# The order of work in the later units and in the beginning, and another split of the expert rows between two engines

## The edit

- `mix_slot` places the steps of units 1 to 3 up to step 20 two picks earlier.
- In units 1 to 3 the logits are made in the order of the PSUM banks, and each half of the heads has its own maxima, negated maxima and exponentials. The root for two of the three output sections is taken together with the third, and the transposes of both halves of the merged rows are issued at one slot.
- The picks 5, 11, 17, 23, 29, 35, 41 and 47 of each unit go from DVE to PE.
- In unit 0 the weights of picks 0 to 3 and the sums of picks 0 and 1 are issued before the pick loop, and the second and third group of gates one step earlier. The last four picks are weighted one by one, the scaling of `yacc` by the gate comes at picks 506 and 507 (before: after 508), and the last pick of PE is summed by half.
- In the beginning the four scale chunks go to the SP queue between the weight tiles (before: POOL's queue), `hT` is ahead of the later ones, and `xT` and the small rows are issued later. The eight squares are added up on DVE, and PE then takes one product instead of eight for norms 0 and 1. The four dots of the latents on chunks 2 and 3 and norm 1 move into the first feed-forward, and ACT copies `arow`.

The diff, cut to its core:

```diff
-    return k % 2 == 1 if 52 <= k < 104 else k % 6 == 5 and k < 120
+    return k % 2 == 1 if 52 <= k < 104 else k % 6 == 5 and 104 <= k < 120
...
+EARLY_WEIGHTS = (0, 2)
+EARLY_SUMS = (0, 1)
+
+
+LAST_PICKS = PICKS * UNITS - 4
...
+def softmax_half(g, last):
+
+    return 2 * g - (last < HEADS) if g else 0
...
-def mix_slot(g, step):
-
-    return PICKS * (g - 1) + BASE_SLOT + step
+def mix_slot(g, step, early=2):
+
+    return PICKS * (g - 1) + BASE_SLOT + step - (early if g and step <= 20 else 0)
...
-            for i in range(4):
+            for i in range(ADA_TURNS):
                 load(A["ada_w0"][i])
+                if i == 2:
+                    sp.wait_ge(cols_in, 16)
+                if i == 3:
+                    sp.wait_ge(h_in_sem, 16)
+                sp.dma_start(scale_rows(i).rearrange("p a b -> p (a b)"), A["ada_t"][4 + i]).then_inc(scale_in(i)[0], 16)
...
+                    if i == 2:
+                        pe.wait_ge(u_low, 1)
+                        mm(bank(norm_bank(0), 0, T), ones[:], sq[:, 0, :], True, True).then_inc(ms_ready, 1)
                     w = tile().rearrange("p (k n) -> p k n", k=2)
...
-                pe.wait_ge(std_ready, 1)
-                norm_sums(1)
...
-                    for h in range(first, last):
-                        out = bank(place(h) // 2, (place(h) % 2) * T + lo, T - lo)
+                    for p in range(first, last):
+                        h = head_at(p)
+                        out = bank(p // 2, (p % 2) * T + lo, T - lo)
                         part = slice(64 * (h % 2), 64 * (h % 2) + 64)
                         mm(out, flip[:], bias_t[:, h, lo:T], True, False)
                         ins = mm(out, qTt[part, h // 2, :], kd[part, h // 4, (t - 1) * P + lo:(t + 1) * P], False, True)
-                    if last == HEADS:
-                        ins.then_inc(logits_done, 1)
+                    ins.then_inc(logits_done, 1)
...
-                    yield mix_slot(g, 29 if half else 33)
+                    yield mix_slot(g, 33 if g else 29)
...
+                            if i == PH - 1:
+                                for n in EARLY_SUMS:
+                                    sum_pick(n)
...
+            sum_pick(last - 1)
+            pe.wait_ge(diag_ready, i + 1)
             for half in range(2):
-                for n in (last, last + 1):
-                    i = pe_picks(n)
-                    pe.wait_ge(diag_ready, i + 1)
-                    ins = mm(bank(6 + half), diag[:, i % DIAGS, :], rows[:, n % SLOTS, D + 512 * half:D + 512 * half + 512],
-                             False, n == last + 1)
-                ins.then_inc(row_used_pe, 1)
+                mm(bank(6 + half), diag[:, i % DIAGS, :], rows[:, last % SLOTS, D + 512 * half:D + 512 * half + 512],
+                   False, True).then_inc(row_used_pe, 1)
...
             act.wait_ge(bones_set, 1)
             squares(0)
             deviation(0)
+            f(exp_a[:], cols[0:64, COLS["a_log"][0]:COLS["a_log"][0] + 1], ACT.Exp)
+            act.wait_ge(weights_consumed, consumed("ada0", 3))
+            f(arow[:, 0, :], psum[0:2, 0:2, :].rearrange("p a b -> p (a b)"), ACT.Identity).then_inc(arow_ready, 1)
+            high(0, 0)
+            act.wait_ge(x_in, 16)
+            act.dma_start(xT[:], A["xT"]).then_inc(x_in, 16)
+            high_input(0)
+            high(0, 2)
             squares(1)
-            f(exp_a[:], cols[0:64, COLS["a_log"][0]:COLS["a_log"][0] + 1], ACT.Exp)
-            for t in range(HIGH_RING):
-                high(0, t)
-            high_input(0)
-            deviation(1)
+            act.wait_ge(rows_in, 16)
+            act.dma_start(sgb[:], A["sgu_b"]).then_inc(rows_in, 16)
+            act.dma_start(sink[:], A["sink"].unsqueeze(0).to_broadcast([P, 2, HEADS])).then_inc(rows_in, 16)
             ffn(0)
...
-                def exponents():
-
-                    act.wait_ge(nmax_ready, g + 1)
-                    for h in range(HEADS):
+                def exponents(first=0, last=HEADS):
+
+                    act.wait_ge(nmax_ready, softmax_half(g, last) + 1)
+                    for h in range(first, last):
                         f(prob[:, h, lo:T] if g else prob_first[:, h, :], bank(h // 2, (h % 2) * T + lo, T - lo) if g else first_logits(h), ACT.Exp,
                           bias=small[:, 1, h:h + 1], accum_out=small[:, 2, h:h + 1])
-                    f(small[:, 3, :], small[:, 3, :], ACT.Exp).then_inc(pexp_ready, 1)
...
-                    yield mix_slot(g, 24)
-                    exponents()
+                    yield mix_slot(g, 21)
+                    exponents(0, HEADS // 2)
+                    yield mix_slot(g, 25)
+                    exponents(HEADS // 2, HEADS)
...
+                def sections_deviation():
+
+                    settle()
+                    f(ostat[:, 1:3], ostat[:, 1:3], ACT.Sqrt, scale=1.0 / 256, bias=eps[:, 0:1]).then_inc(ostd_ready, 1)
+
+                def scale_sections():
+
+                    act.wait_ge(orstd_ready, 2 * g + 1)
+                    for i, (a, b) in ((1, (512, 768)), (2, (768, 1024))):
+                        ins = f(merged[:, a:b], merged[:, a:b], ACT.Identity, scale=ostat[:, i:i + 1])
+                    ins.then_inc(mscaled_ready, 1)
+
+                if g == 0:
+                    sections_deviation()
+                    yield mix_slot(g, 29)
...
+                    if g == 0 and PH - 2 <= i < PH:
+                        weigh_picks(EARLY_WEIGHTS[i - PH + 2])
...
+            def weigh_last(n):
+
+                t, k, i = (n // PICKS) % 2, n % PICKS, pe_picks(n)
+                act.wait_ge(dot_done, n + 1)
+                f(dots[:, t, k:k + 1], dots[:, t, k:k + 1], ACT.Gelu).then_inc(gelu_done, 1)
+                act.wait_ge(gelu_done, LAST_PICKS // 2 + n - LAST_PICKS + 1)
+                f(dots[:, t, k:k + 1], dots[:, t, k:k + 1], ACT.Identity, scale=gate[:, t, k:k + 1]).then_inc(weight_done, 1)
+                act.wait_ge(weight_done, n + 1)
+                act.wait_ge(row_used_pe, i - DIAGS + 1)
+                f(diag[:, i % DIAGS, :], ident[:], ACT.Identity, scale=dots[:, t, k:k + 1]).then_inc(diag_ready, 1)
...
+            def scale_context(i):
+
+                dve.wait_ge(*scale_in(i))
+                settle()
+                for j in range(2):
+                    c = KB + 2 * i + j
+                    ins = v.tensor_tensor_reduce(out=spare[:, j, :], in0=scale_rows(i)[:, j, :], in1=crow[:, 1, :], scale=1.0, scalar=0.0,
+                                                 op0=ALU.mult, op1=ALU.add, accum_out=modsc[:, c:c + 1])
+                tick(ins)
+
+            def scale_latents(i):
+
+                for j in range(2):
+                    c = KB + 2 * i + j
+                    w = scale_rows(i)[:, j, :]
+                    ins = v.tensor_tensor_reduce(out=w, in0=w, in1=crow[:, 0, :], scale=1.0, scalar=0.0,
+                                                 op0=ALU.mult, op1=ALU.add, accum_out=mods[:, c:c + 1])
+                ins.then_inc(ada_step, 1)
+
+            def add_squares(n):
+
+                dve.wait_ge(sq_ready, 4 * n + 4)
+                s = (sq, hsq)[n]
+                tick(tt(s[:, 0:4, :], s[:, 0:4, :], s[:, 4:8, :], ALU.add))
+                settle()
+                tick(tt(s[:, 0:2, :], s[:, 0:2, :], s[:, 2:4, :], ALU.add))
+                settle()
+                tt(s[:, 0, :], s[:, 0, :], s[:, 1, :], ALU.add).then_inc(u_low, 1)
+
+            def scales_first():
                 dve.wait_ge(crow_ready, 1)
                 for i in range(ADA_TURNS):
-                    if i == 3:
+                    scale_context(i)
+                    if i == 0:
+                        dve.wait_ge(crow_ready, 2)
+                    if i < 2:
+                        scale_latents(i)
+                    if i == 0:
+                        add_squares(0)
+                    if i == 2:
                         dve.wait_ge(std_ready, 1)
                         tick(v.reciprocal(rstd[:], std[:]))
-                    dve.wait_ge(ada_in[i], 16)
-                    if i:
-                        dve.wait_ge(ada_step, ADA_FREE + i)
-                    for j in range(2):
-                        w = (aring[:, i] if i < ADA_RING else ada_last)[:, j, :]
-                        c = KB + 2 * i + j
-                        v.tensor_tensor_reduce(out=spare[:, j, :], in0=w, in1=crow[:, 1, :], scale=1.0, scalar=0.0,
-                                               op0=ALU.mult, op1=ALU.add, accum_out=modsc[:, c:c + 1])
-                        ins = v.tensor_tensor_reduce(out=w, in0=w, in1=crow[:, 0, :], scale=1.0, scalar=0.0,
-                                                     op0=ALU.mult, op1=ALU.add, accum_out=mods[:, c:c + 1])
-                    ins.then_inc(ada_step, 1)
+                settle()
+                tick(tt(modsc[:, KB:2 * KB], modsc[:, KB:2 * KB], col("ada_b", KB, KB), ALU.add))
+                settle()
```

(142 more changed lines are left out.)

47 lines of the change are left out of this document (21 added, 26 removed).

## The program it belongs to

```python
def first_block(...):
    for i in range(DEPTH):                       # 2
        m = (silu(c) @ ada_w[i] + ada_b[i])      # scales and shifts
        x = x + 0.5 * m[:, 2] * swiglu(modulate(x, norm_g[i, 0], m[:, 0], m[:, 1]), ...)
        if ctx_in_needed:
            h = h + 0.5 * mc[2] * swiglu(modulate(h, norm_g[i, 0], mc[0], mc[1]), ...)
...
def hybrid_layer(x, ...):
    h = rms_norm(x, norm1_g) * (1 + sc1) + sh1
    q, k, v, cb, cc, ch, su, sv = jnp.split(h @ w_in, split_pts, axis=-1)
    y_attn = sliding_window_attention(q, k, v, attn_sink, rel_bias)
...
    merged = jnp.concatenate([rms_norm(y_attn, ga), rms_norm(y_conv, gc), rms_norm(y_sgu, gs)], axis=-1)
    x = x + g1 * (merged @ w_out)
    h2 = rms_norm(x, norm2_g) * (1 + sc2) + sh2
    x = x + g2 * peer_ffn(h2, peer_wq, peer_sub_keys, peer_down, peer_up)
...
def peer_ffn(...):   # per token: 8 heads, 16 experts each
        u = expert_down[experts]
        act = jax.nn.gelu(jnp.einsum('td,thkd->thk', t, u), approximate=False)
        wgt = gate * act
        return jnp.einsum('thk,thkd->td', wgt, expert_up[experts])
```

## Baseline

| what | before |
|---|---|
| time, median of 3 | 2982.76 us |
| time of the profiled execution, its span | 2984.07 us, 2982.3 us |
| PE, DVE, ACT, POOL busy | 87%, 74%, 38%, 25% |
| DMA moved | 973.30 MB, 661.76 MB of it on the queue of the indirect gathers |
| DMA over the last 18 of 40 slices (74.6 us each) | 398 to 422 GB/s in 16 of them, 388 and 339 in two |
| chain that ended last | PE 52%, DMA 28%, DVE 11%, issue 5%, ACT 4% |
| PE products with the diagonals | x1456, 685 ns each |
| DVE dot of a row, DVE sum of a row | 1225 ns, 1282 ns |

### One profiled run, no edit

One profiled execution on the slowest core, in us unless ns is written; L12 is line 12 of the kernel. 1 busy time (PEld: TensorE's weight loads), 2 busy tenths in 40 slices (PEclk: granted clock), 3 DMA queues, 4 the chain that ended last, 5 costly groups with the idle time before them and its releaser, 6 DMA issues.

```text
span 2982.3 us, 33259 instructions
## 1 busy us (share of the span) xinstructions
PE 2581.3 (87%) x11662; PEld 1857.0 (62%) x11662; DVE 2196.8 (74%) x3892; ACT 1127.5 (38%) x2392; POOL 735.9 (25%) x684
## 2 busy tenths in 40 slices
PE   8999999998999999999986888678786788877556
PEld 5888888796888888888852545225452255522212
DVE  6886866768469878678369666895768956788675
ACT  4434333356243443433432443324433244332212
POOL 0000000004001000000024333443434534344553
PEclk9999999999999999999998999989889789998878
DMA  7766963321369689489689999999999999999998
GB/s 321 262 241 244 371 259 131 113 99 58 120 246 388 268 332 371 156 333 358 251 323 406 414 400 421 420 421 421 398 421 420 419 418 388 421 422 421 421 418 339
DMA packets 135700, 973.30 MB, mean 326 GB/s; under 512 B 15230, under 2 KB 15238, under 8 KB 17937
## 3 DMA queue, kind: packets, MB, share of 16 engines
q0 software_dynamic: 91232, 661.76, 54.4%
q1 hardware_dynamic: 43184, 304.92, 26.8%
q10 hardware_dynamic: 1154, 5.00, 0.5%
HBM read 970.55 MB, written 1.06 MB: 326 GB/s over the span
## 4 chain that ended last, share of the span: by engine, by line
PE 52%; DMA 28%; DVE 11%; issue 5%; ACT 4%; POOL 0%; DVEq 0%; ACTq 0%; POOLq 0%
PE psum L713 50%; DMA rows<-in_peer,eidx 26%; DVE rows L2803 2%; DVE yacc L2009 2%; PE psum L716 2%; DMA arena<-in_ada_t 1%; ACT L1410 1%; DVE arena L2006 1%; DMA wring<-in_keys 1%; DMA wring<-in_w_in 1%; DVE rep L2541 1%; ACT dots L1410 0%; ACT diag L1410 0%; DVE topi L2540 0%; ACT prob L1410 0%
## 5 line engine op out<-in xcount | busy, mean ns | idle before, releaser
L713 PE MATMUL psum<-rows,diag 128*128 128x512 f32 x1456 | 788.6, 685 | 329.5 <-ACT diag L1410 319.3
L2803 DVE CUSTOM_DVE_ANT_0 rows<-rows,h2tok 128x1024 f32<-128x1024 f32 x512 | 626.5, 1225 | 326.6 <-DMA rows<-in_peer,eidx 319.1
L2951 POOL DMA_INDIRECT rows<-in_peer,eidx x512 | 622.2, 1215 | 871.4 <-PE psum L713 567.9
L713 PEld LDWEIGHTS psum<-rows,diag 128*128 128x128 f32 x1456 | 294.2, 214 | 759.7 <-ACT diag L1410 465.3
L2006 DVE TENSOR_TENSOR wlow<-wring,whigh 128x2048 fp32r<-128x2048 f32 x165 | 377.4, 2290 | 124.0 <-ACT whigh L1410 122.3
L1410 ACT ACTIVATE whigh<-wring 128x2048 fp32r<-128x2048 f32 x165 | 315.5, 1914 | 348.0 <-PE psum L713 307.5
L1410 ACT ACTIVATE dots<-dots 128x2 f32<-128x2 f32 x256 | 52.2, 204 | 855.4 <-DVE dots L2803 855.2
L713 PE MATMUL psum<-whigh,u_hi 128*128 128x512 f32 x880 | 346.3, 394 | 4.8 <-DVE u_lo L2009 4.8
L713 PE MATMUL psum<-wlow,u_hi 128*128 128x512 f32 x880 | 343.0, 390 | 0.0
L713 PE MATMUL psum<-whigh,u_lo 128*128 128x512 f32 x880 | 343.0, 390 | 0.0
L2907 POOL DMA_DIRECT2D arena<-in_ada_t x112 | 59.2, 530 | 931.6 <-DVE stage L2155 647.7
(11 more groups left out here) (317 smaller groups left out, 3540.9 us busy)
## 6 DMA issues: line engine op xcount, KB each, us to landing
arena<-in_ada_t POOLq DMA_DIRECT2D x116, 1024.0 KB, 8.5
wring<-in_ffn_w_in SPq DMA_DIRECT2D x110, 1024.0 KB, 6.8
wring<-in_ffn_w_down SPq DMA_DIRECT2D x55, 1024.0 KB, 7.4
wring<-in_w_in SPq DMA_DIRECT2D x32, 1024.0 KB, 9.0
wring<-in_ssd_w_in SPq DMA_DIRECT2D x30, 1024.0 KB, 4.8
wring<-in_peer_wq SPq DMA_DIRECT2D x24, 1024.0 KB, 9.3
wring<-in_w_out SPq DMA_DIRECT2D x15, 1024.0 KB, 9.1
wring<-in_ssd_w_out SPq DMA_DIRECT2D x8, 1024.0 KB, 5.4
```

The lines of the kernel that those rows point to most:

```text
L713: return nc.tensor.matmul(out, lhsT, rhs, start=start, stop=stop, skip_group_check=shared)
L2803: v.tensor_tensor_reduce(out=rows[:, n % SLOTS, 0:D], in0=rows[:, n % SLOTS, 0:D], in1=h2tok[:, t, :], scale=1.0, scalar=0.0, op0=ALU.mult ...
L2951: pool.indirect_dma_start(out=rows[:, n % SLOTS, :], out_offset=None, in_=A[f"peer{u // 2}"], in_offset=bass.IndirectOffsetOnAxis(ap=eidx[ ...
```

## A guess before measuring

PE bounds the kernel up to about 1540 us, then the DMA engines at about 420 GB/s. 2982.8 - 8 (beginning) - 7.5 (picks and mixers) - 3 (end) = 2964 us, range 2955 to 2977.

## Measured

New time over old: 0.9928, so faster.

The kernel after takes 2961.49 us (median of 6 runs, 2961.12 to 2962.87), the kernel before 2982.44 us beside it (6 runs, 2980.35 to 2987.23). The ratio is 0.9928, 95% interval 0.9916 to 0.9941: 21 us less.

What follows compares the result with a forecast made beforehand.

Steps and rivals of the forecast that it cites:

- the middle term: Gathers' phase: four low-rate windows lose 15.4 us against 420 GB/s; half taken, 7.5 us.
- That two things bound the kernel: PE never stops up to about 1540 us; after that the DMA engines run at about 420 GB/s.
- The beginning, 8 us: Before the first feed-forward: last scale chunk lands 4 to 5 us earlier, two latent dots and a copy leave; 8 us.
- The first rows of unit 0: Unit 0's first rows: rate falls to 302 GB/s, a 20 us window losing 5.6 us; half of losses taken.
- The eight picks per unit that go to PE ... bring nothing by themselves: Eight picks per unit moved to PE fall where PE has room, so no gain by themselves.
- The mixers of units 1 to 3: Windows at 351, 365 and 339 GB/s lose 3.3, 2.6 and 3.9 us; half of losses taken.
- The end, 3 us: After the last dot: PE sums four picks in one 8.83 us run; weighted one by one, 3 us less.
- The way to the other side: Late mixers and expert choice: 32 more PE picks, 88 us, pause gathers; end about 2995 us; slower 0.05.

## Looking back

### Why the prediction was right

The forecast was 2964 us, 18.5 us less than before, as a sum of three terms: beginning 8, picks and mixers 7.5, end 3. The kernel took 2961.5 us, 21 less. In the traces of the two kernels the terms are 6.7, 11.8 and 2.7 us. The places were right; the middle term was too small, and inside it two errors partly cancel, so the closeness of the sum is in part luck. The main cause is shown in two halves of nearly the same size. The new beginning, put alone into the kernel before, took 2973.5 us against 2982.4, and the three changes to the picks, put alone into it, 2974.5 us; together that is 16.7 of the 21 us. The first lets PE start on the first feed-forward about 10 us earlier; the second keeps the gathers from standing still at the first rows and shortens the end. The rest goes with the new order of the attention mixers in units 1 to 3: with the old order put back into the kernel after, it took 2967.1 us, 4.6 to 5.6 us more, of which 1.8 us are seen between the rows of the traces.

- **That two things bound the kernel: right.** In the kernel before, PE is busy for 8 or 9 tenths of every slice of the first 1490 us; its last query tiles end at 1536.4 us. With the beginning changed alone, the first feed-forward ended 8.2 us earlier, the first row's dot came 5.7 us and the last row's 8.0 us earlier. Behind the first rows the DMA engines set the pace; their rate in undisturbed windows of 20 us is 420 to 424 GB/s in every run. The Trainium skill (page "DMA: Bandwidth & Descriptors", section "Where 436 GB/s comes from") gives a ceiling of 435 GB/s for the fabric; the traces agree, with no such window above 426. The same section of the Trainium skill has transfers between HBM and SBUF bound at about 358 GB/s; here the measurement decides, and it is 420 GB/s and more with one core at work.
- **The beginning, 8 us: right in size, with a path that was not quite the one forecast.** The forecast had the last chunk of scales 4 to 5 us earlier, and two dots and a copy off the path. The first dot on that chunk started 5.0 us earlier, and PE's first product of the feed-forward 10.5 us earlier (34.4 against 44.9). About 1 us of this is not the change: other executions with the old beginning had that product at 43.9 and 44.0 us. A part was lost again behind it. In the kernel after PE ran 8 of its first products at the lower clock, 0.42 us from start to start against 0.23, 3.4 us in place of 1.8; at the first transposes of the hidden layer (61.4 before, 52.4 after) the lead was 9.0. The Trainium skill (page "TensorE: Matmul & The Clock Gate", section "Wait — 56ns, not 53.3ns?") gives 426.7 and 215.7 ns from start to start for 512 columns at 1.2 and 2.4 GHz; the trace has 0.42 to 0.43 us, as there, and 0.23 us, a little more. At the first row's dot the means of all traces are 1519.0 us with the new beginning and 1526.1 with the old, 7.1 us. That the moved dots find room on DVE was right: from 34 to 224 us PE was busy for 189.3 of 190 us.
- **The first rows of unit 0: the place was right, the size too small.** The window with 302 GB/s was named and priced at 5.6 us, half of which, 2.8 us, was counted; the half was a guess. In the traces 7.6 us went between row 0 and row 48 (128.0 to 120.4 us). In the kernel before the ninth gather waited 8.07 us until PE had done its last query tiles and ACT the first weights; with the first weights and sums made earlier it waits 0.78 us.
- **"The eight picks per unit that go to PE ... bring nothing by themselves": right alone, and wrong in the sum.** With that one line changed in the kernel before it took 2983.0 us against 2983.5. But taken out of the kernel after it cost 3.3 to 4.3 us. Without it the first 48 rows took 125.0 us, with it 120.4. DVE makes the choices of experts there, and once the early sums keep the gathers going, DVE holds them: with the picks on DVE, POOL waited 10.1 us for DVE's sums from 1518 to 1655 us, with them on PE not at all, and the rate at 1580 to 1600 us was 339 GB/s against 397. This is the term that was mis-sized: it was taken as zero. That the two changes give 7.6 us together and 1.9 and 3.0 apart fits with one wait behind the other; the 3.0 rests on one trace.
- **The mixers of units 1 to 3: half of their low windows, 4.9 us, was too much.** Those windows of 20 us rose from 351, 365 and 339 to 419, 413 and 417 GB/s, but others fell (420 to 390 at 2400 us, 422 to 388 at 2620). Between the rows only 1.8 us were won where nothing else differs (2.7 by all traces).
- **The end, 3 us: right in size, half of it by the clock.** 11.3 us from the last dot to the end became 8.6, and 8.7 with the picks' changes alone. But with the last picks left as they were and only the beginning changed, it was 9.9 us: the run of 16 products took 7.45 us there and not 8.83. So 1.3 us are won by weighting the last picks one by one, and 1.4 us are a spell of the lower clock in the trace of the kernel before (granted clock 0.79 over 8 us there, 1.00 in the other), behind an idle wait of 2.26 us. It is not there each time: of the three traces with the old end two have it (11.3 and 11.2 us) and one, behind an idle wait of 2.30 us, does not.
- **The way to the other side,** 32 more picks on PE pausing the gathers: it did not come. PE was busy for 90.7 of 110 us at the first rows (before 76.5), and the DMA engines moved 417 GB/s in place of 390. Its price was too high as well: four times 685 ns is not the time of a pick, as the products overlap. A pick takes PE 1.98 us at the end of the kernel after, and the busy time of all these products rose from 788.6 to 831.5 us, 43 us and not 88.

Left open: against the kernel before, the lead is 8.2 us up to the third feed-forward (826.0 and 817.8 us at the same step) and 6.5 us behind the fourth. In the kernel after the granted clock was 0.97 from 980 to 1020 us and 0.98 from 1020 to 1060, in the kernel before 1.00 in both. That is not a thing of the new beginning: two other kernels with the old one had 0.96 in the second stretch, and one with the new had 1.00 in both. The stretch up to the fourth feed-forward took 394.0 and 395.0 us in the two traces without the fall and 395.4 to 398.0 us in the six with it; what decides between them was not found. The 4.6 to 5.6 us by the clock for the mixers, against 1.8 in the traces, is open too.

### What to carry to other kernels

Where a ring of slots feeds a stage that the DMA engines bound, look at the first reuse of a slot: the whole ring waits for the first consumer, and here that was an engine with tiles of the stage before to do and then weights to wait for (8.07 us of pause on the issuing queue). Two limits that lie one behind the other have to be taken away together: a change that measures as nothing alone (2983.0 against 2983.5 us) was worth 3.3 to 4.3 us beside the other. Price a gain by the time between two events that both kernels have, and not by the lowest windows, which move when the order changes.

### What was not expected of the hardware

An idle spell of 2.71 us on PE was followed by 8 products at half the clock, though ten warm-up products had ended right before it. It is not so each time: of five kernels with this beginning four had 6 to 8 such products behind an idle spell of 2.7 us, and one had none behind 2.63 us. The ten warm-up products themselves took 4.11 us in the kernel before and 2.42 us in the two other kernels that start like it. And the same first half of the program, in traces of five kernels, brought row 0 anywhere from 1515.8 to 1520.9 us, a spread of 5 us that is as large as most of the effects looked for here.
